# 768 own tokens on every core, delta scans in 128-row pairs, and a feed-forward in two parts of 384 tokens

**Profiler page.** The page is one execution under the profiler, slowest core; times in us unless marked ns, Lnnn a source line. Parts: engine busy times, 40 slices in busy tenths (PEclk is TensorE's granted clock), DMA queues, the critical chain, the costliest instruction groups (busy, mean ns, idle before and its releaser), DMA issues.

```text
span 2816.8 us, 39596 instructions; the slowest of 8 cores (2807.1 to 2816.8 us)
## 1 busy us (share of the span) xinstructions
PE 2254.1 (80%) x12370; PEld 1205.0 (43%) x12370; DVE 1301.4 (46%) x3457; ACT 888.3 (32%) x2104; POOL 474.6 (17%) x784
## 2 busy tenths in 40 slices
PE   2177777777777777788988565999999677999996
PEld 1144545454545454555333122444444223444442
DVE  3146676666676767675777845121000342211003
ACT  1145454545454545453444324111000023110000
POOL 1113222322222222222000000111111001111110
PEclk7577686758585858597899567999999888999998
DMA  8943535353535353535333044799899866999995
GB/s 208 172 79 56 80 48 82 48 76 48 80 50 80 50 80 49 82 56 84 63 61 59 21 103 84 129 153 153 147 152 150 204 110 100 153 152 149 150 150 126
DMA packets 126806, 287.05 MB, mean 102 GB/s; under 512 B 11504, under 2 KB 59888, under 8 KB 126608
## 3 DMA queue, kind: packets, MB, share of 16 engines
q0 software_dynamic: 63504, 230.91, 51.0%
q1 hardware_dynamic: 63104, 53.61, 9.3%
HBM read 498.43 MB, written 16.92 MB: 183 GB/s over the span
## 4 chain that ended last, share of the span: by engine, by line
PE 64%; DVE 19%; issue 7%; ACT 5%; DMA 4%; DVEq 0%; POOL 0%; SPq 0%; ACTq 0%; POOLq 0%
PE ps_f L1424 35%; PE ps_f L717 9%; PE ps_i L856 5%; PE ps_j L865 3%; DMA wb<-w_ada 3%; PE ps_j L862 2%; DVE chr L1206 2%; DVE chp L1204 2%; DVE oo L1151 2%; DMA x<-xT 2%; PE ps_s L818 2%; DVE sab L1137 1%; PE ps_s L817 1%; PE ps_k L1403 1%; DVE sa L1138 1%
## 5 line engine op out<-in xcount | busy, mean ns | idle before, releaser
L717 PE MATMUL ps_f<-hT,wb 128*128 128x512 bf16 x1792 | 478.4, 407 | 0.8 <-DVE modT L1289 0.8
L1424 PE MATMUL ps_f<-h,wb 128*128 128x512 bf16 x2048 | 446.3, 381 | 31.2 <-ACT h L1464 31.2
L1424 PE MATMUL ps_f<-rt,wb 128*128 128x512 bf16 x2048 | 446.9, 379 | 3.4 <-DVE rt L1501 3.4
L1424 PEld LDWEIGHTS ps_f<-h,wb 128*128 128x128 bf16 x2048 | 201.2, 98 | 276.3 <-issue 37.4
L1424 PEld LDWEIGHTS ps_f<-rt,wb 128*128 128x128 bf16 x2048 | 200.3, 98 | 245.5 <-issue 4.3
L1394 POOL DMA_DIRECT2D wb<-w x256 | 135.1, 528 | 850.3 <-PE ps_f L1424 838.6
L920 ACT ACTIVATE chq<-ps_i 128x256 fp32r<-128x256 f32 x320 | 122.4, 383 | 456.8 <-PE ps_i L856 456.8
L1501 DVE TENSOR_TENSOR rt<-rl 128x512 bf16<-128x512 f32 x128 | 88.7, 693 | 362.7 <-ACT rl L1470 362.7
L717 PEld LDWEIGHTS ps_f<-hT,wb 128*128 128x128 bf16 x1792 | 165.2, 104 | 166.3 <-issue 37.4
L856 PE MATMUL ps_i<-chq,chp 128*128 128x128 f32 x512 | 141.6, 368 | 108.5 <-DVE chr L1206 55.1
L1505 DVE COPY ft<-ps_f 128x512 f32<-128x512 f32 x32 | 22.1, 692 | 428.2 <-PE ps_f L1424 428.2
(11 more groups left out here) (271 smaller groups left out, 3497.4 us busy)
## 6 DMA issues: line engine op xcount, KB each, us to landing
wb<-w POOLq DMA_DIRECT2D x256, 512.0 KB, 6.8
wb<-w_ada POOLq DMA_DIRECT2D x96, 512.0 KB, 9.0
wb<-w_in POOLq DMA_DIRECT2D x56, 512.0 KB, 6.6
bc<-scr_fm SPq DMA_DIRECT2D x128, 128.0 KB, 8.7
wb<-w_out POOLq DMA_DIRECT2D x32, 512.0 KB, 7.8
x<-xT SPq DMA_DIRECT2D x4, 2048.0 KB, 34.6
x<-xT SPq DMA_DIRECT2D x2, 4096.0 KB, 28.2
y<-ft SPq DMA_DIRECT2D x32, 256.0 KB, 2.4
```

The lines of the kernel that those rows point to most:

```text
L717: ins = e.matmul(PS[bank][:], wb(i)[:, kc, :], hT[:, kc, tk], start=kc == 0, stop=kc == 15)
L1424: ins = e.matmul(PS[BK[j]][:], wb(i)[:, kc, :], rhs, start=kc == 0 and kq == 0, stop=kc == 15 and (kind != 'w2' or kq == 3))
```

**Starting point.**

- median of three runs: 2824.66 us
- profiled execution, slowest core: 2816.8 us span
- spans of the 8 cores: 2807.1 to 2816.8 us
- busy in the span: PE, DVE, ACT, POOL: 2254.1, 1301.4, 888.3, 474.6 us
- 600 to 800 us (delta heads): PE, DVE, ACT, POOL busy: 159.19, 131.03, 92.96, 48.78 us
- the same stretch: granted clock, DMA share: 0.72, 0.43
- 2350 to 2800 us (second half's w1 and w2): PE, DVE busy: 437.28, 61.97 us
- the same stretch: granted clock, DMA share: 0.99, 0.89
- moved by DMA: 287.05 MB, 230.91 MB of it from GpSimd's queue (weights)

**Computes.**

```python
h = rmsnorm(x, pre1) * (1 + scale1) + shift1
proj = h @ w_in                                  # 2048 x 7216
# 8 delta heads (128 x 128), each forward and backward over chunks of 64
aqkv = silu(conv_centred(aqkv)); aq, ak = l2norm(aq), l2norm(ak)
lower = where(strict, (kc * b) @ kc.T * decay, 0)
sol = triangular_solve(lower + I, [vc * b, kc * b * exp(gc)])   # -> u, w
def step(s, ...):
    v_new = u - w @ s
    o = qg @ s + attn @ v_new
    s = s * exp(g_last) + kd.T @ v_new
# 4 mLSTM heads (128 x 256), also forward and backward over chunks of 64
x = x + gate1 * rmsnorm(concat(ya, yb) @ w_out, post1)
h = rmsnorm(x, pre2) * (1 + scale2) + shift2
x = x + gate2 * rmsnorm(square(relu(h @ w1)) @ w2, post2)       # 2048 -> 8192 -> 2048
```

**Modification.** The tokens are dealt out anew. Each core has 768 own tokens (512 and 256) and may carry 512 more (segment E), of which only k and v are needed. A latent sequence goes to two cores, each giving out one half of it; one of the two takes it reversed, so both run the same program. Each also has one prompt; cores 4 to 7 have three prompts. The input norm is over 1280 columns; k and v are projected for 1280, the rest for 768.

A delta head is 16 scan steps in 4 groups of 4. In a step two chunks of two scans lie in one 128-row pair, x and y; keys are stored with zeros in the other half, so that a product with both adds up in one bank. The decay is left out of the keys and applied in the evictions. Four pairs are inverted together: P, P squared and the running product lie in tiles of 128x512 and 128x(4x192). In the feed-forward each weight block is used for both parts of 384 tokens while it is loaded, except for some at the ends of each product, which are fetched for each part. Six PSUM banks take turns, and x1 goes out to DRAM and comes back.

```diff
-NT = 1024
-NTILE = 8
+NT = 1280
+NO = 768
+NTILE = 10
-NA = 64
-NU = 96
+NG = 32
+NB = 32
+NPART = 384
+W1A = 12
+OA, W2A = 10, 12
...
+FU = []
+for _c in range(OA):
+    FU += [('out', _c, 0), ('out', _c, 1)]
+FU += [('out', _c, 0) for _c in range(OA, 16)] + [('out', _c, 1) for _c in range(OA, 16)]
+FU += [('w1', _c, 0) for _c in range(W1A)]
+for _c in range(W1A, 64):
+    FU += [('w1', _c, 0), ('w1', _c, 1)]
+FU += [('w1', _c, 1) for _c in range(W1A)]
+for _c in range(W2A):
+    FU += [('w2', _c, 0), ('w2', _c, 1)]
+FU += [('w2', _c, 0) for _c in range(W2A, 16)] + [('w2', _c, 1) for _c in range(W2A, 16)]
...
+SEGC = {'E': (0, 512), 'B': (512, 512), 'A': (1024, 256)}
+SEGO = {'B': (0, 512), 'A': (512, 256)}
...
+        # TensorE, group n (inversions) and n - 1 (scan), step u of 12
+                m, r = n - 1, u % 3
+                    if r == 0:
+                        e.wait_ge(sem('sab'), G + 1)
...
+                        ins = e.matmul(PS['s'][:, 0:128], kz(h, x), SAb[p][:, 0, :], start=True, stop=zy)
+                        if not zy:
+                            e.matmul(PS['s'][:, 0:128], kz(h, yc), SAb[p][:, 1, :], start=False, stop=True)
...
+                    elif r == 1:
...
+                        e.matmul(PS['s'][:, 0:128], TTB[m % 2][:, G % 4, :], XB[p][:], start=True, stop=True).then_inc(sem('tx'), 1)
+                    else:
...
+                        e.matmul(PS['g'][:, 0:128], KTZ[h % 2][:, x, :], VNS[p][:], start=True, stop=True)
+                        e.matmul(PS['g'][:, 128:256], KTZ[h % 2][:, yc, :], VNS[p][:], start=True, stop=True)
...
+                        e.matmul(PS['g'][:, 256:384], ATT[m % 3][:, G % 4, :], VN[p][:], start=True, stop=True).then_inc(sem('av'), 1)
+                m, k = n, u // 2 + 1
+                if 0 <= m < NG and u % 2 == 0:
...
+                    if k <= 5:
+                        for i in range(4):
+                            ins = e.matmul(PS['i'][:, 128 * i:128 * i + 128], P[:, i, :].bitcast(F32R), Q[:, i, :].bitcast(F32R),
+                                           start=True, stop=True)
+                        ins.then_inc(sem('qm'), 1)
...
+                        c0, c1 = (0, 128) if k == 1 else (128, 192) if k == 5 else (0, 192)
+                        for i in range(4):
+                            o = 512 * (i // 2) + 192 * (i % 2)
+                            ins = e.matmul(PSJ[:, o + c0:o + c1], Q[:, i, :].bitcast(F32R), PRs[:, i, c0:c1].bitcast(F32R),
+                                           start=True, stop=True)
+                    ins.then_inc(sem('pm'), 1)
...
+                pe_item(e, T)
+                pe_fill(e, T)
...
+        # ScalarE
+                if 0 <= m < NG and r == 1:
...
+                    e.activation(VNS[p][:], PS['s'][:, 0:128], AF.Copy, scale=EGLC[:, s, hs:hs + 1])._wait_ge(sem('tx'), G + 1
+                                                                                                        ).then_inc(sem('vns'), 1)
+                    e.activation(VN[p][:], PS['s'][:, 0:128], AF.Copy).then_inc(sem('vn'), 1)
...
+                if 0 <= n < NG and u % 2 == 0 and u <= 8:
+                    k = u // 2 + 1
+                    e.activation(QQ[(k - 1) % 2][:].bitcast(F32R), PS['i'][:].rearrange("p (i n) -> p i n", i=4), AF.Copy
+                                 )._wait_ge(sem('qm'), 5 * n + k).then_inc(sem('qe'), 1)
...
+        # VectorE
+                if 0 <= m < NG and r == 0:
...
+                    e.scalar_tensor_tensor(XB[p][:], PS['s'][:, 0:128], NEGC[:, s, hs:hs + 1], VTp[hs % 2][:, s, :], ALU.mult, ALU.add
+                                           )._wait_ge(sem('ks'), G + 1).then_inc(sem('xb'), 1)
...
+                        e.tensor_tensor(SAb[1 - p][:], SDC[p][:], kv, ALU.add).then_inc(sem('sab'), 1)
+                        e.tensor_tensor(SR[G % 4][:], SDC[p][:], kv, ALU.add).then_inc(sem('s1'), 1)
...
+                if 0 <= n < NG and u % 2 == 0:
...
+                    if k <= 4:
+                        e.tensor_copy(d[:].rearrange("p (a b) n -> p a b n", a=2)[:, :, :, 0:128].bitcast(F32R), psj[:, :, :, 0:128]).then_inc(sem('pe'), 1)
+                    if 2 <= k <= 5:
+                        sr = PRB[dst[k - 1]][:].rearrange("p (a b) n -> p a b n", a=2)[:, :, :, 128:192]
+                        e.tensor_tensor(d[:].rearrange("p (a b) n -> p a b n", a=2)[:, :, :, 128:192].bitcast(F32R), sr, psj[:, :, :, 128:192], ALU.add
+                                        ).then_inc(sem('re'), 1)
```

More of the change, by code:

```diff
@@ new lines, in make_masks @@
+def make_masks():
+    r, c = np.arange(64)[:, None], np.arange(64)[None, :]
+    keep = {'f': (c < r, c > r, c >= r), 'b': (c > r, c < r, c <= r)}
+    m = np.zeros((128, 2, 3, 4, 64), np.float32)
+    for var in range(2):
+        for k in range(3):
+            for j in range(4):
+                lo = 'f' if var == 1 or j % 2 == 0 else 'b'
+                hi = 'f' if var == 1 or j % 2 == 1 else 'b'
+                m[0:64, var, k, j] = -BIG * (~keep[lo][k])
+                m[64:128, var, k, j] = -BIG * (~keep[hi][k])
+    return m.reshape(128, -1)
@@ new lines, in xhalf, with xchunk, ychunk, ydir @@
+def xhalf(s):
+    return 1 - s % 2 if 4 <= s < 8 else s % 2
+def xchunk(s):
+    return s ^ 1 if 4 <= s < 8 else s
+def ychunk(s):
+    return 19 - s if s < 4 else 12 + s if s < 8 else 23 - s
+def ydir(s):
+    return 0 if 4 <= s < 8 else 1
+PATTERNS = []
+for _p in range(2):
+    PATTERNS += [(0, _p, 0, 2, _p, 2, 0), (0, _p, 2, 2, (4 + _p) ^ 1, 2, 0), (0, _p, 4, 4, 8 + _p, 2, 0), (0, _p, 8, 2, 4 + _p, 2, 1),
+                 (1, _p, 8, 2, 3 - _p, -2, 1), (1, _p, 4, 4, 15 - _p, -2, 1)]
+def TA(n, u):
+    return 12 * n + u
@@ L228, in build @@
[L228 to L241, removed]
@@ new lines, in build @@
+    L = Lay(0)
+    WB = [L("wb%d" % i, [128, 16, 128], BF16) for i in range(NR)]
+    ONESB = L("onesb", [128, 128], BF16)
+    IDB = L("identb", [128, 128], BF16)
+    EPSC = L("epsc", [128, 3], F32)
+    modT = L("modT", [128, 96, 2], F32)
+    a1 = L("a1", [128, KC, 2], F32)
+    a2 = L("a2", [128, KC, 2], F32)
+    g1p = L("g1p", [128, KC, 2], F32)
+    g2p = L("g2p", [128, KC, 2], F32)
+    sT = L("sT", [128, KC, 2], BF16)
+    FTMP = L.off
+    CF = L("cf", [128, NCF], F32)
+    IDR = L("idr", [128, 128], F32)
@@ new lines, in build @@
+    EGLC = L("eglc", [128, 16, 8], F32)
+    EGH = L("egh", [128, 16, 2, 8], F32)
+    OSS = L("oss", [128, 6], F32)
+    JNK = L("jnk", [128, 2, 256], BF16)
+    assert L.off <= 40 * K1, L.off
+    yTA = at(40 * K1, "yTA", [128, 8, NO], BF16)
+    L = Lay(52 * K1)
+    OOP = L("oop", [128, 16, 128], F32)
+    OS = L("osum", [128, 6, 128], F32)
+    GR = [L("graw%d" % i, [128, NO], BF16) for i in range(2)]
+    yTB = at(52 * K1, "yTB", [128, 8, NO], BF16)
+    hT = at(66 * K1, "hT", [128, KC, NT], BF16)
@@ new lines, in build @@
+    L = Lay(106 * K1)
+    YK = L("yk", [128, NT], F32)
+    YQ = L("yq", [128, NO], F32)
+    YV = L("yv", [128, NT], F32)
+    VSB = L("vsb", [128, NT], BF16)
+    SQ = [L("sq%d" % i, [128, 512], BF16) for i in range(2)]
+    RVT = [L("rvt%d" % i, [128, 512], F32) for i in range(2)]
+    assert L.off <= 128 * K1, L.off
+    L = Lay(128 * K1)
+    P0 = L("p0t", [128, 4, 128], F32)
+    QQ = [L("qq%d" % i, [128, 4, 128], F32) for i in range(3)]
+    PRB = [L("pr%d" % i, [128, 4, 192], F32) for i in range(3)]
@@ new lines, in build @@
+    OQ = [L("oq%d" % i, [128, 128], F32) for i in range(2)]
+    assert L.off <= 203 * K1, L.off
+    CIN = [at(203 * K1 + 2080 * i, "cin%d" % i, [128, 2, 257], F32) for i in range(2)]
+    L = Lay(106 * K1)
+    X = L("x", [128, KC, NT], F32)
+    SQX = [L("sqx%d" % i, [128, NT], BF16) for i in range(2)]
+    RVX = L("rvx", [128, NT], F32)
+    GW = L("gw", [128, KC, 48], BF16)
+    L = Lay(128 * K1)
+    TZ = L("tz", [128, NTILE, 40], F32)
+    TG = L("tg", [128, NTILE, 40], F32)
+    GL = L("gl", [128, NTILE, 24], F32)
@@ new lines, in build @@
+    L = Lay(128 * K1)
+    KTB[0] = L("ktb0", [128, NTILE, 128], F32)
+    VE[0] = L("ve0", [128, NTILE, 264], BF16)
+    L = Lay(139 * K1)
+    KTB[1] = L("ktb1", [128, NTILE, 128], F32)
+    VE[1] = L("ve1", [128, NTILE, 264], BF16)
+    OG[1] = L("og1t", [128, 2, NO], F32)
+    HB = [L("hb%d" % j, [128, 6, 256], F32) for j in range(2)]
+    HS = L("hs", [128, 6, 256], F32)
+    KBB[1] = L("kbb1", [128, NT], BF16)
+    QB[1] = L("qb1", [128, NO], BF16)
+    DW = [L("dw%d" % i, [128, 2, 128], BF16) for i in range(2)]
@@ new lines, in pool_osb, with pool_osn @@
+    def pool_osb(e, hh):
+        e.wait_ge(sem('oo'), 16 * hh + 16)
+        if hh >= 1:
+            tfull(e, ('ea', hh - 1, 0))
+        pool_half(e)
+        for p in range(2):
+            po = slice(64 * p, 64 * p + 64)
+            ins = e.tensor_tensor(OS[po, 0:4, :], OOP[po, 8 + p:16:2, :], OOP[po, 15 - p:7:-2, :], ALU.add)
+        ins.then_inc(sem('osb'), 1)
+        HALF.append(('osb', hh + 1))
+    def pool_osn(e, hh):
```

(204 more changed lines are left out.)

2568 lines of the change are left out of this document (1403 added, 1165 removed).

**Estimate beforehand.** It took TensorE's matmuls to bound the feed-forward and no engine to be saturated in the delta heads: 2825 - 328 (feed-forward) - 180 (delta heads) + 15 (input) = about 2330 us, range 2230 to 2450 us.

**Effect.** The edit saved 22.7% of the run time.

The changed kernel takes 2185.91 us (median of four runs) against 2826.31 us before in the same rounds: a ratio of 0.7734, 95% interval 0.7719 to 0.7749. It is faster by 23%, and faster than the forecast of 2330 us by more than its range (2230 to 2450 us) allowed. Spans by core are 2166.7 to 2185.2 us, the granted clock 0.863 to 0.876 (before 0.814 to 0.838).

What follows compares the result with a forecast made beforehand.

Steps and rivals of the forecast that it cites:

- 328 us forecast: Output projection and feed-forward: the stage falls from about 1158 us to about 830 us, 328 us less.
- 4608 products at 163 ns: Feed-forward: TensorE sets the pace; 4608 matmuls of 384 columns at 163 ns each take 751 us.
- 60 us were allowed for start, tail and blocks fetched twice: Feed-forward: 60 us added to the matmuls for the start, the tail and blocks fetched twice.
- fewer columns gain less once the weights can't keep up: Feed-forward: for blocks fetched twice, 16 matmuls of 163 ns leave only 2.6 us for 512 KB.
- 180 us forecast: Delta heads: about 30 us a group instead of 35.6 us for two slots, giving 180 us over 32 groups.
- I expect TensorE to keep its 28 us and the gaps to shrink: Delta heads: TensorE's busy time stays at 28 us a group; only gaps shrink, to about 30 us a group.
- 48 instead of 44: Delta-head inversions: a group does 48 matmuls of 128 f32 columns where two slots did 44.
- fewer evictions: Delta heads: what shrinks is the evictions' number; ten 128x256 ScalarE copies become five of 128x512, and VectorE's likewise.
- Two slots were taken as 35.6 us: Delta heads before: 45 evictions in 200 us, four a slot, give 17.8 us a slot, 35.6 us for two.
- The input stage was forecast at +15 us: Input stage: 25% more tokens make it longer by roughly 15 us.
- groups of 47 us by serial scans: Delta heads: longer rounds and four three-step scans serialise, giving back 365 us, for 2877 us; chance of slower 0.02.
- 27 to 34 us a group: Delta heads: the range held for a group's time, giving 2230 to 2450 us for the whole kernel.

**Why the prediction was right on the side and wrong on the size.**

**Main cause.** The kernel went from 2826 to 2186 us (ratio 0.7734). Two stages gave nearly all of it, the delta heads and the feed-forward. The delta heads gained twice what was forecast, for the most part, by elimination, through the inversion of four pairs at once, the pairing of the scans and the new order of the steps, and for a smaller part through the even spread of the projections with its higher clock. 375 of the 632 us by which the profiled spans differ are in the delta heads, where 35.0 us for two slots became 23.3 us for a group of as many chunks, and 298 us in the output projection and feed-forward, 1158 to 860 us. Of the 11.7 us a group, 4.5 are shown by putting parts of the change back: bunching the projections in 20 of 48 steps costs 3.0 us (clock of the stage 0.75 instead of 0.86; the kernel from 0.7734 to 0.8101 of before), splitting the joint f32 product 1.2 us, doing each eviction in two halves nothing, and all three together 4.5 us. The other 7.2 us, about 230 us over 32 groups, stay with all three back at nearly the old clock (0.74, before 0.72): TensorE's busy time is 740 us there against 884 before, and its idle time 160 against 236. Three things in the traces point to where they lie. Inversion rounds waited 115.8 us for evictions before and 0.7 us in that run. The first products of the rounds kept TensorE busy for 173 us before, in bursts of two, and for 137 us there, in bursts of four, for as many products (632 and 640 recorded). The scan's products took 179 us before and 139 us there. No run took these apart, so the division of the 7.2 us is open.

**The feed-forward: 328 us forecast, 298 measured. Right, with one term too small.** The forecast took 4608 products at 163 ns. In the new stage 32 of them take 5.20 us, 162.5 ns each. The Trainium skill, page "TensorE: Matmul & The Clock Gate", section "Wait — 56ns, not 53.3ns?", gives N / 2.4 GHz plus about 2.5 ns between starts, by which an estimate for 384 columns is 162.5 ns; the trace agrees. The last product ends at 2114 us, 789 us after the stage's start. What was mis-sized is the rest: 60 us were allowed for start, tail and blocks fetched twice, and the stage has 860 - 749 - 16 = 95 us beside its 4608 products and its 96 sums of squares. The tail alone takes 71 us, in part because x1 has to come back from DRAM for the second part. From 2123 us SyncE's queue (SPq) issues the stores of the first part (L1841) and those loads (L1842) in turn, and the last load lands at 2157 us; only then the second part is added up. Pieces of the chain of waits (start us, length us, what), the first from w1:

```profile
1498.93 5.20 PE ps_f L1941 x32
...
2114.40 0.57 DVE ft L2045
...
2125.07 5.45 SPq L1841
...
2150.07 6.58 DMA x1r<-x_d
2156.74 0.76 DVE ft L2115 x2
...
2177.07 1.02 POOLq L2135
```

That fewer columns gain less once the weights can't keep up was only touched on by the forecast. With 384 columns in the old kernel and each block still fetched twice, the stage took 1002 us: 156 us of the gain come from the columns alone, 142 need the rest. The stream there reached 171 GB/s written. The blocks are read as float32 and written as bf16, so an estimate of the reads is twice that, 342 GB/s. The Trainium skill, page "HBM Reference", section "Specifications (TRN2)", has about 358 GB/s for each of the two cores that share a memory; this run comes near it.

**The delta heads: 180 us forecast, 375 measured. Here the prediction failed.** The forecast took TensorE's busy time for two slots as fixed and let only its idle gaps shrink, to about 30 us a group. The failed step is "I expect TensorE to keep its 28 us and the gaps to shrink": busy time fell from 27.6 us to 19.8 us a group, gaps from 7.4 to 3.5 us. Three things were wrong in it, and they do not account for all of the miss; the 7.2 us above stay with the rest of the change.

- It averaged over a head. 159 us busy in 200 us at a clock of 0.72 is a mixture of stretches with projections at 0.84 to 0.95 and stretches without at 0.50. At the lower level a product takes twice as long: four of 512 columns in the new kernel took 1.72 us from start to next start at a clock of 0.50 (from 600.32 us) and 0.86 us at 1.00 (from 606.08 us). And the change spread the projections over 40 of 48 steps. With them bunched again in the new kernel the clock falls to 0.75 and busy time grows by 47 us, idle time by 51 us. Unread products put into the old kernel's slots without projections raised the clock of its delta heads from 0.72 to 0.81 and made it 22 us faster. The Trainium skill, page "TensorE: Matmul & The Clock Gate", section "What's actually happening", says that "the default state is throttled, and activity releases the throttle". The kernel with bunched projections agrees, at 0.50 between them; one stretch of the old kernel with the unread products does not show it, at 0.50 with TensorE busy for 91% of it.
- It counted the inversions' f32 products as "48 instead of 44", in units of 128 columns, so as slightly more work. The 44 was a misreading: the kernel before runs 28 such products a slot, 56 for two (314 recorded in the 11.2 slots from 600 to 800 us). And the cost goes by count more than by columns: the busy time is 0.175 to 0.177 us for 64, 128 and 192 columns alike, and a group has 45 products instead of 56. 12 more products at equal columns cost 1.2 us a group. The load of their weights may lie behind it: 212 ns each in the new delta heads, where a bf16 block takes 99 to 109 ns. The Trainium skill, page "TensorE: Matmul & The Clock Gate", section "Weight-path perf modes — Fast Weight Load (FWL) and DoubleRow", has the fast weight load on only where the type is not FP32. These rows agree with it; that the load sets the rate is an inference from them, not shown.
- It laid the whole gain to fewer evictions. Doing each in two halves in the new kernel changed nothing (0.7729 against 0.7734), though VectorE and ScalarE worked longer (499 and 383 us against 485 and 373). An eviction costs only where a round waits for it, and no round does in the new order. What the smaller number would have brought in the old order was not measured.

**The small terms.** Two slots were taken as 35.6 us, from a count of evictions in 200 us; they took 35.0. The input stage was forecast at +15 us and took +26; the mLSTM stage was to stay and took +15. The forecast's way to a slower kernel, groups of 47 us by serial scans, was not seen: TensorE's waits in the scan stayed near what they were, 97.9 us before for the first product of a step and 79.7 us after.

**The range.** 27 to 34 us a group excluded what was measured, 23.3. Its lower end was about TensorE's old busy time, taken as a floor although the clock was 0.72 in it.

**What to carry to other kernels.**

A stretch's busy time is no floor while its granted clock is below 1: split it into the stretches at either level, look at what runs in the slow ones, and ask whether the change fills them. Count f32 products of 64 to 192 columns by number as well as by columns, and count them in the kernel's text before and after. When the columns per weight block are cut, compare the block's products with the time of its fetch, and share the block if the fetch is longer.

**What was not expected of the hardware.**

Work added to TensorE can shorten a kernel: 784 unread products, an estimated 84 us at full clock, and the whole was 0.9922 of before (0.9907 to 0.9937). Part of them filled waits that were there anyway, as the rounds' waits for evictions fell from 115.8 to 56.4 us. It works only in part: with them the clock still stood at 0.50 from 439 to 478 us at a busy share of 91%, and why it did not rise there is open. A 192-column f32 product took 0.175 us of busy time and a 128-column one 0.177 us in the same stage.
